# Two-layer encoder trunk: norm gains applied ahead of the transposes, parts made from PSUM, reordered copies at the seams, a weight panel held behind the gathers

## What was changed

- **Norm 1.** The gain is multiplied into `xn` as a row broadcast over the partitions (loaded by GpSimd's queue), in the same operation as the reciprocal root. After the transposes ScalarE writes the high part straight from PSUM (`turned_high`) and VectorE the rest straight from PSUM. The copy `scaledT` is gone.
- **End of a branch.** ScalarE makes `oH` right behind the last output, ahead of the last gate copy and of the next weight chunk. In branch A it goes straight from PSUM to `oH`, and `oL` too is made from PSUM.
- **Branch B's projections.** The folded rope tables are made in 6 operations instead of 24, ahead of branch A's gates; two weight chunks are split by halves; the last two head transposes stand inside the attention's first step, behind one whole column block of the gate projection, and the first score maxima are taken earlier.
- **Tables.** ScalarE loads a function table by a tiny activation ahead of the place that needs it.
- **Layer boundary and end.** Panel 1 of the next layer (2 MB) waits for the last gather, where only panel 2 did. GpSimd waits for the stores itself. The final gains are loaded during the expert stage of the last layer instead of behind the last gather.

```diff
 def gate_units(br, q):
     n = len(BRANCH_ITEMS[br])
+    if br == 1:
+        return KT + (GATE_UNITS - LATE_UNITS - KT) * (q - 1) // (n - 1) if q else 0
     return (GATE_UNITS - LATE_UNITS) * q // n
...
         def dense_loads(l, js):
             for j in js:
-                if j == DRING and l:
+                if j == 1 and l:
                     sp.wait_ge(gathered[2 * TT - 1], 16 * l)
...
     def _(pool):
+        def load_gain(l):
+            pool.dma_start(gain_rows[:], a["norm1_g"][l:l + 1].broadcast_to([P, D])).then_inc(gain_in, 16)
+
+        load_gain(0)
...
             pool.wait_ge(tab_ready, l + 1)
+            if l + 1 < DEPTH:
+                load_gain(l + 1)
+            else:
+                pool.dma_start(fing[:], a["final_norm_g"].rearrange("(o d) -> o d", o=1).broadcast_to([P, D])).then_inc(fing_in, 16)
             pool.wait_ge(y_all, l + 1)
+            for q in range(2):
+                pool.wait_ge(y_stored[q], 16 * NWIN * (l + 1))
...
-        pool.dma_start(fing[:], a["final_norm_g"].rearrange("(o d) -> o d", o=1).broadcast_to([P, D])).then_inc(fing_in, 16)
...
+                if q == 0 and last_heads:
+                    head_transposes()
                 if n < items[-1]:
                     scores(br, n + 1)
+                if q == 0 and last_heads:
+                    head_transposes()
+                    pe.wait_ge(tr_out, cnt_["tr"])
                 turn(n)
...
-            for _ in range(2):
-                head_transposes()
-            pe.wait_ge(tr_out, cnt_["tr"])
-            attention(l, 1)
+            attention(l, 1, last_heads=2)
...
+        def turned_high(l, t):
+            g = norm_tiles["n1", l] + t
+            act.wait_ge(nt_done, g + 1)
+            for h in range(2):
+                act.activation(hH[:, 4 * h:4 * h + 4, t * P:(t + 1) * P],
+                               bank[4 + 2 * (g % 2) + h][:].rearrange("p (k t) -> p k t", k=4), ACT.Copy).then_inc(h_high, 1)
+                own(h_high)
...
+        def load_table(func):
+            act.activation(warm, eps[:], func)
...
+            if br == 0:
+                load_table(ACT.Sqrt)
             outputs(items[-1])
             if br == 0:
                 act.activation(hsq[:], hsq[:], ACT.Sqrt, scale=1.0 / P, bias=eps[:, 0:1]).then_inc(sq_root, 1)
                 own(sq_root)
+                for h in range(4):
+                    act.wait_ge(sub_turned, 4 * l + h + 1)
+                    act.activation(oH[h][:], bank[4 + h][:], ACT.Copy, scale=subg[:, l:l + 1]).then_inc(o_high, 1)
+                    own(o_high)
+            else:
+                for k in range(4):
+                    act.activation(oH[k][:], oT[:, k, :], ACT.Copy).then_inc(o_high, 1)
+                    own(o_high)
             gate_out(KT - 1)
             high_chunks(l, [up[1]])
-
-        def high_heads():
-            for k in range(4):
-                act.activation(oH[k][:], oT[:, k, :], ACT.Copy).then_inc(o_high, 1)
-                own(o_high)
...
-            for h in range(4):
-                act.wait_ge(sub_turned, 4 * l + h + 1)
-                act.activation(oT[:, h, :], bank[4 + h][:], ACT.Copy, scale=subg[:, l:l + 1]).then_inc(sub_out, 1)
-                own(sub_out)
-                act.activation(oH[h][:], oT[:, h, :], ACT.Copy).then_inc(o_high, 1)
-                own(o_high)
             sigmoids()
+            load_table(ACT.Sqrt)
...
-                if i == TT:
-                    high_chunks(l, chunks_of("bq")[1:])
-                if i == 2 * TT:
-                    high_chunks(l, chunks_of("gate1")[:1])
+                if i in (TT, TT + 1):
+                    high_half(l, chunks_of("bq")[1], i - TT)
+                if i in (2 * TT, 2 * TT + 1):
+                    high_half(l, chunks_of("gate1")[0], i - 2 * TT)
+            load_table(ACT.Exp)
...
-            for q in range(2):
-                act.wait_ge(y_stored[q], 16 * all_windows)
             act.wait_ge(o["store"], 32 * nov + 32)
             act.sem_inc(y_all, 1)
+            load_table(ACT.Sqrt)
...
-                dve.tensor_scalar(xn[:, g % 2, :], src(t), rstd[:, t:t + 1], None, ALU.mult).then_inc(xn_ready, 1)
+                if dst is None:
+                    dve.scalar_tensor_tensor(out=xn[:, g % 2, :], in0=src(t), scalar=rstd[:, t:t + 1], in1=gcol,
+                                             op0=ALU.mult, op1=ALU.mult).then_inc(xn_ready, 1)
+                else:
+                    dve.tensor_scalar(xn[:, g % 2, :], src(t), rstd[:, t:t + 1], None, ALU.mult).then_inc(xn_ready, 1)
...
-                    ins = dve.tensor_tensor(scaledT[:, g % 2, 4 * h:4 * h + 4, :],
-                                            bank[4 + 2 * (g % 2) + h][:].rearrange("p (k t) -> p k t", k=4),
-                                            gcol[:, 4 * h:4 * h + 4].unsqueeze(2).broadcast_to([P, 4, P]), ALU.mult)
-                v(ins)
-                v(dve.tensor_copy(hH[:, :, tok], scaledT[:, g % 2]))
-                dve.tensor_tensor(hL[:, :, tok], scaledT[:, g % 2], hH[:, :, tok].bitcast(F32),
-                                  ALU.subtract).then_inc(nt_out, 1)
+                    dve.wait_ge(h_high, 2 * (TT * key[1] + t) + h + 1)
+                    ins = dve.tensor_tensor(hL[:, 4 * h:4 * h + 4, tok], bank[4 + 2 * (g % 2) + h][:].rearrange("p (k t) -> p k t", k=4),
+                                            hH[:, 4 * h:4 * h + 4, tok].bitcast(F32), ALU.subtract)
+                ins.then_inc(nt_out, 1)
...
-                dve.tensor_tensor(oL[:, k, :], oT[:, k, :], oH[k][:].bitcast(F32), ALU.subtract).then_inc(o_split, 1)
+                if br == 0:
+                    dve.scalar_tensor_tensor(out=oL[:, k, :], in0=bank[4 + k][:], scalar=subg[:, l:l + 1], in1=oH[k][:].bitcast(F32),
+                                             op0=ALU.mult, op1=ALU.subtract).then_inc(o_split, 1)
+                else:
+                    dve.tensor_tensor(oL[:, k, :], oT[:, k, :], oH[k][:].bitcast(F32), ALU.subtract).then_inc(o_split, 1)
```

More of the change, by code:

```diff
@@ L49 @@
 YROWS = NE * ROWS + MAXOV * WIN
-NSMALL = 13 * DEPTH + 6
+NSMALL = 12 * DEPTH + 7
 QW = 256
@@ L247, in _build @@
     lam = sb("lam", [P, DEPTH])
+    warm = lamd[:, 0:1]
     eps = sb("eps", [P, 1])
@@ L301, in _build @@
     xn = at("xn", [P, 2, D], 48)
-    scaledT = at("scaledT", [P, 2, KT, P], 56)
-    roped = at("roped", [P, 2, CW], 64)
-    raw = at("raw", [P, 4, CW], 66)
+    gain_rows = at("gain_rows", [P, D], 56)
+    roped = at("roped", [P, 2, CW], 38)
+    raw = at("raw", [P, 4, CW], 72)
     tmp = at("tmp", [P, 512], 70)
@@ L307, in _build @@
     junk = at("junk", [P, D], 72)
-    foldc = at("foldc", [P, 2, TT, 2, 32], 72)
-    folds = at("folds", [P, 2, TT, 2, 32], 74)
+    foldc = at("foldc", [P, 2, TT, 2, 32], 34)
+    folds = at("folds", [P, 2, TT, 2, 32], 36)
     iota = at("iota", [P, QW], 76)
@@ L357, in _build @@
     early_in = sem("early_in")
+    gain_in = sem("gain_in")
+    h_high = sem("h_high")
     const_made = sem("const_made")
@@ L390, in _build @@
     sq_root = sem("sq_root")
-    sub_out = sem("sub_out")
     o_high = sem("o_high")
@@ L436, in _build @@
     fing_in = sem("fing_in")
-    fing = at("fing", [P, D], 48)
-    yfin = at("yfin", [P, 2, D], 52)
+    fing = at("fing", [P, D], 56)
+    yfin = at("yfin", [P, 2, D], 60)
     block = ctx.enter_context(nc.Block())
@@ L524, in _ @@
         dense_load(0, 0)
-        sp.dma_start(gcols[:, 0, :], col(a["norm1_g"][0], KT), allow_slow_non_contiguous=True).then_inc(early_in, 16)
         sp.dma_start(cosA[:], a["cos_a"].rearrange("(t p) c -> p t c", p=P)).then_inc(early_in, 16)
@@ L534, in _ @@
         for l in range(DEPTH):
-            if l:
-                load(gcols[:, 2 * l, :], col(a["norm1_g"][l], KT))
             load(gcols[:, 2 * l + 1, :], col(a["norm2_g"][l], KT))
@@ L766, in first_scores, with attention @@
             scores(br, l * NI + BRANCH_ITEMS[br][0])
-        def attention(l, br):
+        def attention(l, br, last_heads=0):
             items = [l * NI + n for n in BRANCH_ITEMS[br]]
@@ L1038, in own, with squares @@
             act.wait_ge(s, made[s.name])
-        def squares(key, nt, src, ready):
+        def turned_high(l, t):
[5 more added lines that the diff above has]
+                own(h_high)
+        def squares(key, nt, src, ready, between=lambda t: None):
             g0 = norm_tiles[key]
@@ L1047, in squares @@
                 own(std_done)
+                between(t)
         def dense_out(dst, cols):
@@ L1077, in _ @@
         first_chunks(0)
-        squares(("n1", 0), TT, lambda t: xres[:, t, :], lambda t: act.wait_ge(x_in, 16))
+        squares(("n1", 0), TT, lambda t: xres[:, t, :], lambda t: act.wait_ge(x_in, 16), lambda t: t and turned_high(0, t - 1))
+        turned_high(0, TT - 1)
         for t in range(2):
@@ L1094, in high_half, with attention @@
             own(act_high)
-        def attention(l, br):
+        def attention(l, br, last_heads=lambda: None):
```

(69 more changed lines are left out.)

## The program it belongs to

```python
h = rms_norm(x, norm1_g[l])
aq, ak, av, bq, bk, bv, cq, gl = split(h @ w_in[l])
oa = rms_norm(diff_attention(rope(aq), rope(ak), av, lam), subln_g[l]) * (1.0 - lam_init)   # 4 heads, 2 maps each
ob = gqa_attention(rope(rms_norm(bq, q_norm_g[l])), rope(rms_norm(bk, k_norm_g[l])), bv)    # 8 heads on 2
oc = memory_attention(cq, mk, mv)                                                           # into 256 memory tokens
merged = sum(sigmoid(gl[i]) * (o_i @ w_up_i) for i in (a, b, c))
x = x + merged @ w_out[l]
h2 = rms_norm(x, norm2_g[l])
experts, weights = hier_route(h2, ...)            # 2 of 32 experts for each token
x = x + sum over the two: weight * (silu(h2 @ w_gate[e]) * (h2 @ w_up[e])) @ w_down[e]
# after both layers:
out = rms_norm(x, final_norm_g)
```

## Where the time went without the edit

| | before |
|---|---|
| median of 3 runs | 2315.16 us (2315.04 to 2316.68) |
| the profiled execution | 2317.4 us, span 2315.6 us |
| TensorE matmul busy | 2021.9 us (87%) |
| VectorE, ScalarE, GpSimd busy | 837.1, 694.0, 41.2 us |
| mean granted TensorE clock | 0.946 |
| chain that ended last | PE 71%, DMA 13%, DVE 7%, issue 4%, ACT 3% |
| matmul busy from 255 to 310 us (branch B's projections, layer 0) | 42.42 of 55.00 us, granted clock 0.91 |
| matmul busy from 1165 to 1200 us (norm 1, layer 1) | 23.48 of 35.00 us, granted clock 0.73 |
| matmul busy from 1200 to 1240 us (behind it) | 39.28 of 40.00 us, granted clock 1.00 |
| VectorE's cast of a norm tile's high part (at 1175.81 us) | 0.69 us |
| VectorE's 16 + 8 small operations that fold gains into the rope tables (from 256.50 to 259.31 us) | 0.18 to 0.22 us each |
| a table load of ScalarE | 1.28 us |

### One profiled run, no edit

One profiled execution on the slowest core, in us unless ns is written; L12 is line 12 of the kernel. 1 busy time (PEld: TensorE's weight loads), 2 busy tenths in 40 slices (PEclk: granted clock), 3 DMA queues, 4 the chain that ended last, 5 costly groups with the idle time before them and its releaser, 6 DMA issues.

```text
span 2315.6 us, 29684 instructions
## 1 busy us (share of the span) xinstructions
PE 2021.9 (87%) x10904; PEld 1275.8 (55%) x10904; DVE 837.1 (36%) x1762; ACT 694.0 (30%) x1316; POOL 41.2 (2%) x47
## 2 busy tenths in 40 slices
PE   7999889999599898988769988999895989889992
PEld 5976866778543333333368776678792433333330
DVE  3556564436532000000074756553645300000002
ACT  3256466342301111111123654654430111111111
POOL 0000000000100000000010000000001000000001
PEclk9999999999789999999979998999997999999996
DMA  7285311213559999999832121122255899999994
GB/s 219 80 282 172 109 37 37 81 66 117 234 212 423 427 427 428 429 429 428 364 110 73 55 73 37 37 73 74 77 214 216 338 429 428 427 429 429 429 425 160
DMA packets 98900, 551.93 MB, mean 238 GB/s; under 512 B 21920, under 2 KB 24352, under 8 KB 73888
## 3 DMA queue, kind: packets, MB, share of 16 engines
q1 hardware_dynamic: 80752, 491.13, 52.2%
q0 software_dynamic: 5232, 38.28, 4.7%
q10 hardware_dynamic: 12800, 20.98, 2.5%
HBM read 518.90 MB, written 52.43 MB: 247 GB/s over the span
## 4 chain that ended last, share of the span: by engine, by line
PE 71%; DMA 13%; DVE 7%; issue 4%; ACT 3%; POOL 1%; DVEq 0%; ACTq 0%; SPq 0%; POOLq 0%
PE bank L944 19%; DMA ring<-in_w_exp_up 11%; PE bank L684 9%; PE bank L685 9%; PE bank L686 9%; PE bank L958 8%; PE bank L758 3%; PE bank L793 3%; ACT wH L1086 1%; PE bank L945 1%; PE bank L807 1%; PE bank L952 1%; PE bank L695 1%; PE bank L803 1%; PE bank L959 1%
## 5 line engine op out<-in xcount | busy, mean ns | idle before, releaser
L945 PE MATMUL bank<-ring,xw 128*64 128x512 f32 x1280 | 578.4, 608 | 0.0
L944 PE MATMUL bank<-ring,xw 128*64 128x512 f32 x1024 | 465.4, 611 | 58.4 <-DMA ring<-in_w_exp_up 39.5
L1773 DVE TENSOR_TENSOR hid<-sg,bank 64x512 f32<-64x512 f32 x80 | 55.2, 692 | 818.6 <-ACT sg L1279 818.5
L944 PEld LDWEIGHTS bank<-ring,xw 128*64 128x64 f32 x1024 | 141.9, 141 | 345.7 <-issue 345.7
L958 PE MATMUL bank<-ring,hidT 128*64 128x512 f32 x640 | 291.2, 602 | 38.0 <-issue 37.6
L959 PE MATMUL bank<-ring,hidT 128*64 128x512 f32 x640 | 293.0, 605 | 0.0
L684 PE MATMUL bank<-wH,hH 128*128 128x256 f32 x832 | 240.5, 289 | 10.3 <-DVE hL L1400 4.2
L686 PE MATMUL bank<-wH,hL 128*128 128x256 f32 x832 | 237.8, 286 | 0.0
L685 PE MATMUL bank<-wL,hH 128*128 128x256 f32 x832 | 236.6, 284 | 0.0
L1279 ACT ACTIVATE sg<-bank 64x512 f32<-64x512 f32 x80 | 47.1, 588 | 573.2 <-PE bank L945 573.2
L684 PE MATMUL bank<-hH,wH 128*128 128x512 f32 x448 | 188.4, 421 | 3.6 <-ACT av L1053 2.6
(11 more groups left out here) (248 smaller groups left out, 2725.3 us busy)
## 6 DMA issues: line engine op xcount, KB each, us to landing
ring<-in_w_exp_up SPq DMA_DIRECT2D x64, 2048.0 KB, 18.7
ring<-in_w_exp_down SPq DMA_DIRECT2D x64, 2048.0 KB, 16.8
ring<-in_w_exp_gate SPq DMA_DIRECT2D x48, 2048.0 KB, 18.7
ring<-in_w_in SPq DMA_DIRECT2D x22, 2048.0 KB, 7.8
spare<-in_w_exp_gate SPq DMA_DIRECT2D x16, 2048.0 KB, 24.2
ybuf<-ysb ACTq DMA_DIRECT2D x160, 128.0 KB, 9.6
ring<-in_w_out SPq DMA_DIRECT2D x4, 2048.0 KB, 8.0
blocks<-xbuf SPq DMA_DIRECT2D x16, 512.0 KB, 6.8
```

Of the source, the lines that this page charges most:

```text
L944: first = pe.matmul(bank[q][0:WIN, :], xw[q][:, k, :], g[:, k, :], start=(k == 0), stop=(k == KT - 1))
L945: last = pe.matmul(bank[q][WIN:P, :], xw[q][:, k, :], u[:, k, :], start=(k == 0), stop=(k == KT - 1))
```

## A guess before measuring

Outside the weight-streaming expert stages, TensorE and its stops at seams were taken to bound the kernel. 19 + 14 + 6 + 7 - 2 = 44 us saved, 42 taken: 2273 us, range 2258 to 2291.

## Measured

Run time went down by 3.0%.

| | before | after |
|---|---|---|
| median | 2315.92 us (2315.04 to 2317.93) | 2244.95 us (2243.46 to 2248.14) |
| ratio | | 0.9695 (95% interval 0.9683 to 0.9708) |
| span of the profiled execution | 2315.6 us | 2245.9 us |
| TensorE matmul busy | 2021.9 us (87%) | 2005.3 us (89%) |
| mean granted TensorE clock | 0.946 | 0.956 |

It runs as many matmuls as before (10904), yet TensorE is busy with them for 16.6 us less.

A forecast was written before the change was run, and what follows sets the result against it.

The forecast's parts named there:

- Branch ends: At six branch ends, TensorE's 23.8 us of waits for `oL` nearly vanish, part comes back in branch A: 19 us.
- a new wait in branch A: In branch A the folds stand ahead of the gates, so the third up product should wait some 2 to 3 us.
- Branch B's projections: Waits for `roped` (17.7 + 7.5 us) lose the 3.7 us wait and about half the others: 14 us for both layers.
- some of the low clock: Low granted clock (0.91) going with the `roped` waits; some of it should go, within the 14 us for both layers.
- Norm 1: VectorE, per norm tile, drops gain step and cast: 1 to 1.5 us on each layer's first tile, little on later ones.
- Boundary: Between the layers, holding panel 1 back gives 3 us and the gathers about 1; with the start, 6 us.
- The 3 us for the last store: At the layer boundary, holding panel 1 back gives 3 us; the store takes 5.34 us there, 2.28 at layer 1's end.
- The 1 us for the gathers: At the layer boundary, the gathers give about 1 us with panel 1 held back.
- Tail: At the kernel's end, final gains loaded early leave VectorE's own chain: 7 us.
- Given back: Broadcasting 0.5 MB during each weight stream costs about 1 us each; 2 us taken off the sum.
- The way to the other side: ScalarE and VectorE fall behind at every seam, TensorE's idle spells move, clock lower: 2322 us; chance of slower 0.02.

## Afterwards

### Why the prediction had the right sign and too small a size

**The main cause.** The 71.0 us come mostly from TensorE's stops in the dense stages. They went, and with them went a low clock behind them, which the forecast left almost without a price. From the first `xn` of each layer to its last gates of branch C the time fell from 1014.5 to 949.8 us: 40.4 us of idle time and 24.3 us of shorter matmuls. That the clock is a cause and not a companion was shown on the kernel before: with unused matmuls put into its stops, and nothing moved earlier, it took 2300.2 instead of 2314.9 us, and the granted clock in the stretch behind the last scores of branch B rose from 0.83 to 1.00. "TensorE: Matmul & The Clock Gate" of the Trainium skill (Part 1, What's actually happening) puts it as "the default state is throttled, and activity releases the throttle". The filled kernel agrees, with those 0.83 and 1.00.

**Branch ends: forecast 19 us, measured 25.2.** The step was to price the vanished waits for `oL`, 23.8 us in total, at their length, less a new wait in branch A. The stops behaved nearly so: the waits went to 0.9 us, the forecast new wait came (4.8 us in two places, on the gates), and one came in branch C that was not forecast (1.1 us per layer). The six ends lost 15.7 us of idle time. The step that failed is the clock, put at nothing: 9.5 us more came from the matmuls' own time. With the old order of ScalarE's copies put back alone, the kernel took 2265.6 us, 20.7 us more than after, and the clock at the ends of B and C was 0.91 to 0.96 again. At the end of A the order gained nothing: a stop for `oL` of up to 2.7 us became one of up to 2.4 us for the gates, behind the fold operations.

**Branch B's projections: forecast 14 us, measured 27.0.** This step failed most. It took off the 3.7 us stop in each layer and about half of the other waits for `roped`, which is some 16 us by its own figures (7.5 and half of 17.7), and "some of the low clock" besides, and then booked 14, so that nothing of the clock was in the sum. The waits fell by 21.2 us (from 25.2 to 4.0). The stretch from the last gates of A to the last scores of B became 27.0 us shorter over both layers: 19.2 us of idle time and, with the same 887 matmuls per layer, 7.9 us of matmul time. The low clock reached into branch B's attention, where TensorE never stopped: it was 0.99 and 0.97 there and is 1.00 now. The attention is 4.8 us shorter; about 3.4 us of that is the clock (an estimate, from these shares of its 84.5 and 86.0 us), and the rest are 6 matmuls per layer that now stand ahead of it. With the last two head transposes put back ahead of the attention, the kernel took 2259.9 us, 15.0 more than after; with the folds, the load of the root table and the whole chunks put back it took 2252.7 us, 7.7 more. The place of two transposes, with the gate units dealt to cover them, was the larger part.

**Norm 1: forecast 1 to 1.5 us on the first tile of each layer, little on later ones.** Wrong by a factor of about four. Done alone on the kernel before, the part gave 11.3 us (2303.2 against 2314.5), with 5.0 and 5.2 us between the first `xn` and the first score of each layer. The step that failed is that only the first tile counts: in layer 1 the chain that ended last ran, before, through VectorE's rest of all four tiles. 2.1 and 2.3 us of the gain were the matmuls' own time, and the clock rose from 0.98 and 0.93 to 1.00 and 0.94.

**Boundary: forecast 4 us, measured 1.1.** The 3 us for the last store came: it took 2.27 instead of 5.34 us, and 4.71 us with panel 1 let go ahead of the gathers again. The 1 us for the gathers did not: from the store's landing to the first combine it was 12.5 us, against 11.5 before. The last products ahead of the store took 1.0 us longer as well (14.8 instead of 13.7 us from the last `silu` to ScalarE's last copy), so the boundary as a whole, from the last `silu` of layer 0 to the first `xn` of layer 1, is only 1.1 us shorter. The same stretch took 30.2 to 33.0 us in three other kernels that hold the panel back (32.5 here), and letting the panel go cost the whole kernel 1.8 us, within the spread. So what the boundary is worth isn't settled.

**Tail: forecast 7 us, measured 7.4.** Right, in the mechanism too: from the first final combine to the last `yfin` the kernel is 7.4 us shorter, as VectorE no longer waits for the final gains (7.7 us before).

**Given back: forecast 2 us.** About 4 us: from the last gates of C to the last `silu` of layer 0 the kernel after is 2.3 us longer, and in layer 1 to the first final combine 1.8 us. The forecast put it down to the rows of gains that are broadcast there, at about 1 us each; no run shows that price. With the norm part alone, which loads no row in layer 1, that stretch of layer 1 was 2.1 us longer too (611.9 against 609.7 us), and the filled kernel, which loads none, was 4.0 us shorter than before over the stretch of layer 0 (585.0 against 588.9 us). So these stretches move by as much for other reasons, and the cause stays open.

**The way to the other side** was that the spells of idle TensorE only move. Small ones did move, in branches A and C (7.0 us together, on the gates); the others were covered by work that was already there.

**What adds up.** Putting single parts back cost 20.7 us (the order at the branch ends), 15.0 us (the place of the transposes), 7.7 us (folds, root table and chunks) and 1.8 us (the panel); the norm part alone gave 11.3 us and the tail measured 7.4. That is 63.9 of the 71.0 us. The rest was not traced to a part.

### What to carry to other kernels

Stops of TensorE like those here (2.9 to 5.0 us) are priced at their length plus the slower matmuls behind them, which may lie in the next stage, where TensorE shows no idle time at all: compare the granted clock and the matmul busy time of both sides of a stop. Here the whole was 1.6 times the idle time over the dense stages (64.7 us for 40.4). Parts that the next product waits for go first in the helping engine's order, and a move of that kind is checked against what the same engine must deliver next, as the gates of branch A show: there the early folds cost about 3 us per layer (39.1 against 35.9 us with the folds, the root table and the chunks put back). Filling a stop with unused matmuls is a cheap way to learn how much of its cost is clock.

### What the runs showed of the hardware

- After a stop of 3.75 us the same 128x256 product went from 0.28 to 0.42 us about 1 us into the new work, at a granted clock of 0.50 (1.2 GHz). Further on in the same projections four waits of 0.44 to 1.38 us left the clock at 1.00, and after one of 2.92 us it was 0.50 again. So the short waits did not do what the long ones did.
- With the last two head transposes ahead of branch B's attention, a stop of 5.0 us and one of 1.3 us behind it cost 8.5 us per layer: 6.0 us of idle time and 2.5 us of slower matmuls, these in part in the attention behind, where TensorE did not stop (clock 0.97).
- A table load of ScalarE took 1.28 us, and the root that needed it started 1.30 us after the load did. "ScalarE: Activation LUTs" of the Trainium skill (What ACT_TABLE_LOAD costs) has about 1283 ns for the load, which the trace agrees with.
- The last store of layer 0 took 5.34 us beside the load of panel 1, 2.27 us without it, and 4.71 us when that load was put back.
